# The inner mLSTM cell: the next chunk's keys and values are turned ahead of the state update products

### Which function is being tuned?

```python
def step(carry, xs):
    C, n, m = carry
    qc, kc, vc, ic, fc = xs
    ...
    s = jnp.einsum('bthd,bjhd->btjh', qc, kc) * w_intra
    num = jnp.einsum('btjh,bjhd->bthd', s, vc) + w_inter[..., None] * jnp.einsum('bthd,bhde->bthe', qc, C)
    den = jnp.sum(s, axis=2) + w_inter * jnp.einsum('bthd,bhd->bth', qc, n)
    h = num / jnp.maximum(jnp.abs(den), jnp.exp(-m_t))[..., None]
    ...
    C_new = decay[..., None, None] * C + jnp.einsum('bjhd,bjhe->bhde', kc * wk[..., None], vc)
    n_new = decay[..., None] * n + jnp.einsum('bjh,bjhd->bhd', wk, kc)
```

### Which lines change?

`pre` is split into its two halves: `turn_in` (the eight transposes, with the waits for the chunk's load and for the buffers) and `scores_in` (the scores, with their waits). In the loop over the chunks, `turn_in(c + 1)` now stands ahead of the four products of the state update, and `scores_in(c + 1)` stays behind them. The work is the same, and so are the programs of the other engines.

```diff
--- before.py
+++ after.py
@@ -1526,6 +1526,11 @@
     def cell_pe(pe, h):
         def pre(c):
 
+            turn_in(c)
+            scores_in(c)
+
+        def turn_in(c):
+
             n, x = ROWN[c], chunk_in(c)
             sample = c == NCH - 1
             wait_chunk(pe, h, c)
@@ -1539,6 +1544,11 @@
                     src = kv3[:, i - 1, k, :] if sample else x[:, i, k, 0:n]
                     last = pe.transpose(bank[0:SR if sample else n, k * P:(k + 1) * P], src, ident[:, :])
                 last.then_inc(sem("kv_t"), 1)
+
+        def scores_in(c):
+
+            n, x = ROWN[c], chunk_in(c)
+            sample = c == NCH - 1
             pe.wait_ge(sem("sw_done"), due(NCH * h + pre_no(c)))
             pe.wait_ge(sem("small_read"), due(NZ * h + (c + 1 if 0 < c < NCH - 1 else 0)))
             for k in range(4):
@@ -1622,6 +1632,8 @@
                 last = pe.matmul(pm[0][0:n, :], w[r][0:n, 0:n], v[r][0:n, :], start=(c == 0 and i == 0), stop=(i == 2))
             last.then_inc(sem("small_ready"), 1)
             pe.wait_ge(sem("kv_lo"), due(2 * NP * h + 2 * c + 2))
+            if c + 1 < NP:
+                turn_in(c + 1)
             for k in range(4):
                 u = u_tile(c, k)
                 pe.wait_ge(sem("c_done"), due(NU * h + u - 1))
@@ -1629,7 +1641,7 @@
                     last = pe.matmul(U_[u % 2], w[r][0:n, k * P:(k + 1) * P], v[r][0:n, :], start=(i == 0), stop=(i == 2))
                 last.then_inc(sem("u_ready"), 1)
             if c + 1 < NP:
-                pre(c + 1)
+                scores_in(c + 1)
             if c >= 1:
                 sample_numerator(c - 1)
             if c == NP - 1:
```

### What does the profiler show before the change?

How to read it: one execution, slowest core, us unless ns; L and a number is a source line. 1 busy time by engine, 2 the same in 40 slices (tenths; PEclk the granted TensorE clock), 3 DMA queues, 4 the chain that set the end, 5 groups by cost and what they waited for, 6 DMA issues and landing times. The chain is left out here.

```text
span 2509.9 us, 35405 instructions
## 1 busy us (share of the span) xinstructions
PE 2266.5 (90%) x13331; PEld 1959.5 (78%) x13331; DVE 1016.4 (40%) x1834; ACT 751.8 (30%) x1550; POOL 330.9 (13%) x408
## 2 busy tenths in 40 slices
PE   5999989978979999999999999955998988899988
PEld 3999967746969989998898899844667667668657
DVE  3301246632234321331233024223854863763873
ACT  2215657731043322332233223212311311321320
POOL 0000023310000000000000000001521521430530
PEclk8999989966999999999999999986988987998999
DMA  6711030002422232223222322235763753664661
GB/s 199 93 55 43 26 79 29 1 15 75 131 52 69 78 122 79 77 78 131 62 74 99 114 62 77 92 89 178 239 176 101 224 173 113 189 196 115 190 211 71
DMA packets 307073, 268.46 MB, mean 107 GB/s; under 512 B 60642, under 2 KB 252610, under 8 KB 306831
## 3 DMA queue, kind: packets, MB, share of 16 engines
q1 hardware_dynamic: 293034, 217.48, 29.1%
q10 hardware_dynamic: 13880, 48.77, 5.9%
HBM read 164.75 MB, written 102.40 MB: 106 GB/s over the span
## 5 line engine op out<-in xcount | busy, mean ns | idle before, releaser
L377 DVE TENSOR_TENSOR sb_wlo<-sb_wraw,sb_whi 128x1024 fp32r<-128x1024 f32 x100 | 122.3, 1225 | 620.3 <-ACT sb_whi L372 617.3
L393 PE MATMUL ps<-sb_h1h,sb_whi 128*128 128x360 f32 x1152 | 255.7, 330 | 12.6 <-DVE sb_h1l L439 8.9
L393 PE MATMUL ps<-sb_h1h,sb_wlo 128*128 128x360 f32 x1152 | 253.3, 328 | 1.9 <-issue 1.9
L393 PE MATMUL ps<-sb_h1l,sb_whi 128*128 128x360 f32 x1152 | 253.7, 328 | 0.0
L393 PEld LDWEIGHTS ps<-sb_h1h,sb_whi 128*128 128x128 f32 x1152 | 200.1, 190 | 16.4 <-issue 11.9
L393 PEld LDWEIGHTS ps<-sb_h1h,sb_wlo 128*128 128x128 f32 x1152 | 200.5, 189 | 2.4 <-issue 2.4
L393 PEld LDWEIGHTS ps<-sb_h1l,sb_whi 128*128 128x128 f32 x1152 | 200.8, 190 | 0.0
L372 ACT ACTIVATE sb_whi<-sb_wraw 128x1024 fp32r<-128x1024 f32 x100 | 106.0, 1061 | 115.7 <-PE ps L393 91.1
L1611 PE MATMUL pm<-sb_cst,sb_qs 128*128 128x512 f32 x256 | 136.8, 617 | 0.9 <-DVE sb_swb L1772 0.5
L1039 ACT ACTIVATE sb_st<-ps 128x1080 f32<-128x1080 f32 x48 | 51.5, 1072 | 239.7 <-PE ps L393 232.0
L393 PE MATMUL ps<-sb_hh,sb_whi 128*128 128x360 f32 x480 | 114.7, 347 | 8.4 <-DVE sb_hl L439 8.4
(11 more groups left out here) (383 smaller groups left out, 4656.7 us busy)
## 6 DMA issues: line engine op xcount, KB each, us to landing
sb_scs<-state_mlstm_c SPq DMA_DIRECT2D x32, 1024.0 KB, 5.4
sample_mlstm_c<-sb_scs SPq DMA_DIRECT2D x32, 1024.0 KB, 4.8
sb_wraw<-mlstm_w_in SPq DMA_DIRECT2D x48, 512.0 KB, 3.8
sb_wraw<-swa_w_in SPq DMA_DIRECT2D x20, 512.0 KB, 4.6
scratch_ga<-sb_st ACTq DMA_DIRECT2D x16, 540.0 KB, 2.7
scratch_gb<-sb_st ACTq DMA_DIRECT2D x16, 540.0 KB, 2.7
scratch_v<-sb_st ACTq DMA_DIRECT2D x16, 540.0 KB, 2.7
scratch_q<-sb_st ACTq DMA_DIRECT2D x16, 540.0 KB, 2.7
```

The costliest lines, as they stand in the source:

```text
L377: dve.tensor_tensor(wlo[q][:, :], wraw[q][:, :], whi[q][:, :].bitcast(F32), ALU.subtract)\
L393: last = pe.matmul(ps[s][:, g, 0:GRP], w[:, kk, c * P:(c + 1) * P], x[:, kk, g * GRP:(g + 1) * GRP], start=(kk == 0 and i == 0), stop=(kk ...
```

### How long did it take before?

| | |
|---|---|
| median of 3 runs | 2506.99 us (2499.8 to 2510.76) |
| the profiled execution, its own time | 2511.85 us |
| its span in the profile | 2509.9 us |
| its mean granted TensorE clock | 0.929 |
| TensorE busy, share of the span | 2266.5 us, 90% |
| VectorE busy | 1016.4 us, 40% |
| ScalarE busy | 751.8 us, 30% |
| GpSimd busy | 330.9 us, 13% |

### What was expected?

VectorE's chain up to the normalised output, not shortened, was taken to bound most chunks. A loss of 6 to 10 us against 4 to 7 us back summed to plus 2 or 3 us: 2509 us, range 2486 to 2527.

### What happened to the run time?

The edit cost 0.81% of the run time.

The kernel became slower: 2529.15 us (median of 6 runs, 2522.82 to 2530.78) against 2508.34 us before (6 runs), a ratio of 1.0081 with a 95% interval of 1.0062 to 1.0100. That is 20.8 us; the profiled execution took 2530.78 us, its span is 2529.0 us against 2509.9. The clock granted to TensorE is the same, 0.930 on average against 0.929, and so is the work.

A forecast was written before the change was run, and what follows sets the result against it.

The forecast's parts named there:

- the wait only moves: At the turn back: TensorE comes about 1 us earlier but waits for VectorE's output; the chunk gains 0.2 us at most.
- the cost is 0.3 to 0.5 us in some 20 of 32 chunks, 6 to 10 us: Ahead of the state update: transposes needing the next chunk's load delay the first product and VectorE's update; 6 to 10 us lost.
- four or five chunks in which TensorE was late: At the turn back, where TensorE came after VectorE's output: 1 to 1.5 us gained in each, 4 to 7 us back.
- The other side: In the state update's wait: VectorE's chain has slack, up to 25 of 30.8 us are filled, kernel about 2482 us.

### Why was the prediction wrong?

**The main cause.** The change lost 20.8 us, mainly through two delays of the first of the four state update products. TensorE now waits ahead of it for the next chunk's load, and the next chunk's eight transposes (the turn) stand ahead of it. With the turn left where the change puts it but reading a tile that needs no load, the kernel took 2517.45 us in place of 2529.15: the ratio to the kernel before fell from 1.0081 to 1.0036, so waiting for the load ahead of the update cost 0.45% of 2508 us, 11 us. With the turn then moved behind the second product as well, it fell to 0.9987: standing ahead of the first product, and not behind the second, cost another 0.49%, 12 us. What is left of the change once both are gone is a gain of 0.13%, 3 us. Undone in the other order, the move behind the second product gives 17 us (1.0014) and the missing load wait 7 us more, since the turn then waits less for the load (7.6 us in place of 11.7). So the sum of the two is shown; how it splits depends on the order. By the intervals of the ratios each of these four differences is uncertain by some 4 to 7 us.

The profiles, one execution of each kernel, show the two in the chunks themselves. Take the 28 chunks of 128 rows that turn a next one, each from its first product within the chunk to the next chunk's first numerator. They took 232.5 us in all before the change, 247.5 with it, 234.4 without the load wait and 223.5 with the turn also behind the second product: 13.1 us for the load wait and 10.9 us for the place ahead of the first product. Outside these chunks something is lost that neither delay explains. The four chunks of 16 rows took 2.6 to 2.8 us more in all in every kernel with the turn moved, wherever it stood, and the stretches behind them 1.9 to 5.3 us more.

**That the wait only moves: right.** The forecast said that TensorE would come to the turn back of the finished chunk early and wait there for VectorE's output. It does: the wait inside the update fell from 30.8 to 11.5 us, and a new wait of 17.3 us stands ahead of the turn back. VectorE's chain from its first state update to that output took the same 4.2 us before and after in chunk 7 of the third head, and it sets the time there.

**That the cost is 0.3 to 0.5 us in some 20 of 32 chunks, 6 to 10 us: the wrong step.** Both parts of that term were named, the transposes ahead of the first product and the wait for the load, but they were sized from one chunk (chunk 5 of the third head) where both are small. Its forecast of 0.3 us came out as 0.38 there (its own figures, 2194.3 and then 0.8 and 0.7 us, add up to 0.2). Over the kernel the term was too small by more than half: 11 + 12 = 23 us. Most of what it missed is the load wait. In the profile without that wait, twelve of the 28 chunks were 0.48 to 0.75 us longer than before the change, 7.3 us in all, and the other sixteen 5.4 us shorter in all, close to the forecast's loss and gain; the load wait came on top with 13.1 us.

- In that chunk VectorE was held up already before the change. Its 128x1 operation of the denominator took 1.20 us there, and ended with GpSimd's 1.28 us product that had begun at 2193.26:

```profile
2193.26 1.28 POOL L1456 TENSOR_TENSOR sb_qs<-sb_chin,sb_wnt 128x512 f32<-128x512 f32 x1 [1.53 <-DMA sb_chin<-scratch_v]
...
2193.36 1.20 DVE L1830 TENSOR_TENSOR sb_cs<-sb_cs,sb_hcol 128x1 f32<-128x1 f32 x1
...
2220.69 0.16 DVE L1830 TENSOR_TENSOR sb_cs<-sb_cs,sb_hcol 128x1 f32<-128x1 f32 x1
```

In chunk 7 of the same head, the last row, the same operation took 0.16 us. The Trainium skill, page "SBUF — State Buffer", section "SBUF: two separate sides", says that VectorE, in an operation with two inputs from SBUF, and GpSimd contend for a shared pair of ports, and that whoever comes second blocks for the whole instruction. This trace agrees for GpSimd's product of two tiles: 1.20 us against 0.16, and in ten of the 28 chunks before the change this operation or the one ahead of it was held up in that way. It does not agree for GpSimd's scaling of one tile (L1474), which in six chunks ran on for 0.5 us or more behind the same VectorE operation and left it at 0.16 us, as here in chunk 2 of the first head:

```profile
1760.62 2.35 POOL L1474 TENSOR_SCALAR sb_kwz<-sb_k,sb_blkm 96x512 fp32r<-96x512 f32 x1 [0.16 <-issue]
...
1762.14 0.16 DVE L1830 TENSOR_TENSOR sb_cs<-sb_cs,sb_hcol 128x1 f32<-128x1 f32 x1
```

So in chunk 5 of the third head the transposes were hidden behind a delay that was there anyhow. In a chunk without it, chunk 7, the first state update moved from 1.92 to 2.55 us after the chunk's first product, and the turn back by 0.59 us.

- In chunk 5 of the third head the turn began 0.5 us later than it would have without its wait for the load. In ten of the 28 chunks it began 0.5 to 2.3 us later than in the others, where it began 0.78 us behind the chunk's first product. Measured as above, these ten took 13.9 us more in all than before the change and the other eighteen 1.1 us more. The load is issued in a queue behind a sample state that waits for a store, up to 5.6 us; TensorE had not waited for it in any of these chunks before the change, when the transposes stood late. The same wait put alone into the kernel before made it take 2520.06 us, a ratio of 1.0041.

**That four or five chunks in which TensorE was late would give back 4 to 7 us: somewhat high.** In the profiled run one of the 28 chunks before the change was late in that way (chunk 2 of the third head), after the granted clock had fallen (0.66 on average from 2152 to 2157 us, 1.00 before and behind; the transposes took 1.91 us in place of 1.03), and it became 1.70 us shorter, a little over the 1 to 1.5 us of the forecast. With both costs taken away the gain is 3 us by the ratio, with an interval from none to 6.5.

**The other side.** The way named to a faster kernel, 25 of the 30.8 us filled, would need slack in VectorE's chain. There is little: with both costs taken away, the turn back starts at 7.00 us in place of 7.07 after the first product of chunk 7 of the third head, and at 6.57 in place of 6.89 in the like chunks of the first and the fourth. The 28 chunks were 9.0 us shorter in that profile, of which the late chunk makes 1.7, and 4.0 came from five chunks in which VectorE's first state update itself began 0.5 to 1.1 us earlier, so not from the filled wait. The kernel's gain of 3 us is less because of the chunks of 16 rows and the stretches behind them.

What stays open is why the chunks of 16 rows got longer, and the stretch between such a chunk and the next. In all but two of the 24 stretches of the six profiles it begins at a granted clock of 0.50, the lower level, which rises to 1.00 at another moment each time. Its length (4.6 to 7.3 us) can't be put down to an order of the products from one profile of each kernel.

### What carries over to other kernels?

Before work is moved into an engine's wait, ask what follows the wait and what the work itself waits for: here a wait put ahead of the state update, with nothing else moved, held up everything behind it on TensorE and cost 0.41%. A wait in the middle of a hand-over between two engines was better filled at the wait, behind the pieces that start the other engine (0.9987), than ahead of them (1.0036). And a loss per chunk is read from several chunks, the least disturbed first, since a chunk that is already held up hides it.

### What did the runs show that was not expected?

A single added wait on a transfer, put ahead of the state update with no instruction moved, cost 0.41%. The load seems far ahead of its use (3.8 us in chunk 5 of the third head before the change, from 2193.26 to 2197.06), but TensorE's order gave it that room.

With no load in play, the same turn, 1.03 us of TensorE, costs 9 us or gains 3, by whether the first two of the four update products, some 0.7 us each, stand behind it or ahead of it.
